# A hybrid decoder layer: more gathered expert rows ahead of the dense stage, one-hots on two engines, roots as exp(-ln/2)

### What is the reference?

```python
def rmsnorm(x, g):
    xf = x.astype(F32)
    y = xf * lax.rsqrt(jnp.mean(xf * xf, axis=-1, keepdims=True) + EPS)
    return (y * g.astype(F32)).astype(x.dtype)
...
    x = x + mixed @ lw['w_out']
    hx = rmsnorm(x, lw['norm_x'])
    ...
    x = x + ox.astype(x.dtype) @ lw['wo_x']
    hf = rmsnorm(x, lw['norm_ffn'])
...
# the expert layer, for a block of 128 tokens
        g = jax.nn.softmax(fs, axis=-1)
        act = jax.nn.gelu(jnp.einsum('td,thkd->thk', tb, u_tab[eid]).astype(F32), approximate=False)
        w = (g * act).astype(tb.dtype)
        return jnp.einsum('thk,thkd->td', w, v_tab[eid])
```

### What was edited?

Four things. The norms' and heads' roots: `Sqrt` on ScalarE with scale and reciprocal on VectorE become `Ln` (with scale and bias) and `Exp` (with -1/2) on ScalarE, with one table set loaded ahead. The lists of attention and of the state pairs are put in another order on all three engines, in the pairs of the first group above all. The rows ahead of the dense stage go from 100 to 181, and are spread in smaller portions. The one-hots: the plain half is made on ScalarE (`Abs`, then `Relu(1 - x)`), the weighted half on VectorE in one operation for each token, and the first 32 of 66 portions are made between the key searches.

```diff
         def norm_act(act, k, cols):
+            act.wait_ge(s_sqsum, DC // 2 + k)
+            hold(act, s_root, k)
+            act.activation(nrt[:, 0:cols], pst[:, 0, 0:cols], ACT.Ln, bias=eps, scale=1.0 / D).then_inc(s_var, 1)
             act.wait_ge(s_var, k + 1)
-            act.activation(nrt[:, 0:cols], nrt[:, 0:cols], ACT.Sqrt).then_inc(s_root, 1)
+            hold(act, s_h, DC * k)
+            act.activation(nrstd[:, 0:cols], nrt[:, 0:cols], ACT.Exp, scale=-0.5).then_inc(s_root, 1)
...
         def norm_dve(dve, o, k, src, dst, gain, cols):
-            dve.wait_ge(s_sqsum, DC // 2 + k)
-            dve.tensor_scalar(nrt[:, 0:cols], pst[:, 0, 0:cols], 1.0 / D, EPS, ALU.mult, ALU.add).then_inc(s_var, 1)
             dve.wait_ge(s_root, k + 1)
-            o.step(dve.reciprocal(nrstd[:, 0:cols], nrt[:, 0:cols]))
...
         def attention_dve(...)
...
                 dve.wait_ge(s_qkroot, 2 * G + j + 1)
-                o.step(dve.reciprocal(rt2[:, j, 0:cols], rt2[:, j, 0:cols]))
...
         def pairs_pe(...)
+            sampled = ssd and gi == 0
+            quarter(0, 0)
+            if sampled:
+                if s % (NP_ // 2):
+                    sample_turned(s - 1)
+                sample_rows()
+            quarter(0, 1)
+            if ssd:
+                broadcast()
+            quarter(0, 2)
+            if ssd:
+                turned()
+            quarter(0, 3)
+            quarter(1, 0)
+            if ssd:
+                states()
+            quarter(1, 1)
+            if sampled:
+                sample_max()
+            quarter(1, 2)
+            if sampled:
+                sample_shift()
+            if ssd:
+                outputs()
+            if sampled:
+                sample_sums()
+            quarter(1, 3)
+            if sampled:
+                sample_values()
...
         def pairs_dve(...)
+            if ssd and gi == 0:
+                if s % (NP_ // 2):
+                    sample_out(s - 1)
+                products(0)
+                inputs()
+                products(1)
+                gaps()
+                products(2)
+                decayed()
+                products(3)
+                sample_max()
+                carried()
+                sample_diag()
+                sample_state()
+                sample_shift()
+                sample_update()
+                sample_weights()
+                mixed()
+            elif ssd:
+                inputs()
+                rows_dve(dve, o, nrows[0])
+                gaps()
+                decayed()
+                rows_dve(dve, o, nrows[1])
+                carried()
+                rows_dve(dve, o, nrows[2])
+                mixed()
...
-        R_ATT, R_SSD, R_CROSS, R_WO = 4, 3, 1, 4
+        R_ATT, R_SSD, R_CROSS, R_WO = (1, 1, 1, 1, 2, 1), (2, 1, 2, 1), 2, 12
         R_OUT = tuple(1 + n % 2 for n in range(DC))
-        R_SEL = tuple(hd % 2 for hd in range(PH))
-        R_GATE = tuple(int(q % 8 == 7) for q in range(NQ))
+        R_SEL, R_GATE = 1, 1
...
-        def gates_dve(dve, o, q):
+        def highs_dve(dve, q):
...
-            o.step(dve.tensor_tensor(high, iota, value(0), ALU.is_equal))
-            o.last(dve.tensor_tensor(low, iota, value(1), ALU.is_equal))
-            o.step(dve.tensor_tensor(high, high, value(2), ALU.mult))
-            dve.sem_inc(s_hot, 1)
+            for i in range(4):
+                t = 4 * q + i
+                dve.tensor_scalar(hots[:, q % 2 * 2 + 1, i * P:(i + 1) * P], co("iota"), flat[:, 0, t:t + 1],
+                                  flat[:, 2, t:t + 1], ALU.is_equal, ALU.mult).then_inc(s_hot, 1)
+
+        def lows_act(act, q):
...
+            low = hots[:, q % 2 * 2, :]
+            for i in range(4):
+                t = 4 * q + i
+                act.activation(low[:, i * P:(i + 1) * P], co("iota"), ACT.Abs, bias=flat[:, 1, t:t + 1],
+                               scale=-1.0).then_inc(s_low, 1)
+            act.wait_ge(s_low, 5 * q + 4)
+            act.activation(low, low, ACT.Relu, bias=1.0, scale=-1.0).then_inc(s_low, 1)
...
         def experts_dve(dve, o):
             pick_dve(dve, o, 2, 2, sel[:, 0:2, :])
             for hd in range(PH):
                 o.renew()
                 later_keys(dve, o, hd)
-                rows_dve(dve, o, R_SEL[hd])
+                for q in range(NQ_HALF * hd // PH, NQ_HALF * (hd + 1) // PH):
+                    highs_dve(dve, q)
+                    if q % 2:
+                        rows_dve(dve, o, R_SEL)
             pick_dve(dve, o, 3, 3, sel[:, 2:4, :])
-            o.renew()
-            for q in range(NQ):
-                gates_dve(dve, o, q)
-                rows_dve(dve, o, R_GATE[q])
+            for q in range(NQ_HALF, NQ):
+                highs_dve(dve, q)
+                if q % 2:
+                    rows_dve(dve, o, R_GATE)
```

More of the change, by code:

```diff
@@ L36 @@
 EPS = 1e-6
+LN_EXP = "natural_log_exp_and_others"
 S_CONV = 4
@@ L503, in roots @@
                 for j in range(2):
+                    act.wait_ge(s_qksum, 2 * G + j + 1)
+                    act.activation(rt2[:, j, 0:cols], pst[:, j, 0:cols], ACT.Ln, bias=eps,
+                                   scale=1.0 / AD).then_inc(s_qkvar, 1)
+                for j in range(2):
                     act.wait_ge(s_qkvar, 2 * G + j + 1)
-                    act.activation(rt2[:, j, 0:cols], rt2[:, j, 0:cols], ACT.Sqrt).then_inc(s_qkroot, 1)
+                    act.activation(rt2[:, j, 0:cols], rt2[:, j, 0:cols], ACT.Exp, scale=-0.5).then_inc(s_qkroot, 1)
             if do_att:
@@ L519, in attention_act @@
             if do_att:
+                exps(1)
+            if do_proj:
+                copy_out(1)
+                squares(1)
+            if do_att:
                 copy_map(1)
@@ L544, in block @@
                 dve.tensor_scalar(negmax[:, :], negmax[:, :], -A_SCALE, None, ALU.mult).then_inc(s_shift, 1)
+                rows_dve(dve, o, rows[2 * b])
                 dve.wait_ge(s_exp, 2 * at_ + b + 1)
@@ L591, in attention_dve @@
                     dve.tensor_copy(vs[:, g, :], raw[:, 2, GT:TA]).then_inc(s_qs, 1)
-            rows_dve(dve, o, rows - rows // 4 - rows // 2)
+            rows_dve(dve, o, rows[5])
         def store_kv(eng, gi, g):
@@ L906, in quarter, with broadcast @@
                     project(pe, gi, "zx", i, j, H[gi], 4 * n, 4 * n + 4, cols)
[L908 to L917, removed]
+            def broadcast():
                 pe.wait_ge(s_pairs, S + 1)
@@ L938, in pairs_pe, with states @@
                 m.then_inc(s_xT, 1)
[L939 to L952, removed]
+            def states():
                 pe.wait_ge(s_xdec, S + 1)
-                if gi == 0:
-                    pe.wait_ge(s_a5, s + 1)
                 for b in range(NB):
@@ L958, in pairs_pe, with outputs @@
                 m.then_inc(s_state, 1)
[L959 to L966, removed]
+            def outputs():
                 pe.wait_ge(s_hst, S + 1)
@@ L978, in pairs_pe, with sample_rows @@
                 m.then_inc(s_y, 1)
[L979 to L982, removed]
+            def sample_rows():
+                hold(pe, s_opvc, s)
+                pe.wait_ge(s_qm, s + 1)
+                pe.wait_ge(s_rowc, 2 * g + 2)
+                for b in range(2):
+                    m = pe.matmul(pst[:, b, :], ones[0:TS, :], qmask[0:TS, b * 512:(b + 1) * 512], start=True, stop=True)
+                m.then_inc(s_qrow, 1)
@@ new lines, in sample_max, with sample_shift, sample_sums @@
+            def sample_max():
+                pe.wait_ge(s_gapd, 2 * S + 2)
+                pe.wait_ge(s_m1, s + 1)
+                pe.transpose(pst[0:16, 0, 0:P], m1, ident).then_inc(s_m1T, 1)
+            def sample_shift():
+                pe.wait_ge(s_mdiag, s + 1)
+                pe.matmul(pst[:, 0, P:P + 16], ones[0:16, :], mdiag[0:16, :], start=True, stop=True).then_inc(s_mrow, 1)
+            def sample_sums():
+                pe.wait_ge(s_pe5, s + 1)
+                pe.matmul(pst[:, 0, 192:256], ones, s5[:, 0:PAGES, :].rearrange("p a b -> p (a b)"),
+                          start=True, stop=True).then_inc(s_den, 1)
@@ new lines, in sample_values, with sample_turned @@
+            def sample_values():
+                pe.wait_ge(s_a5, s + 1)
+                for k in range(PAGES):
+                    pe.wait_ge(s_page[k], s * 32 + 32)
+                    for b in range(2):
+                        m = pe.matmul(pst[0:AH, b, :], a5[:, k, :], kv[:, k, b * 512:(b + 1) * 512],
+                                      start=(k == 0), stop=(k == PAGES - 1))
+                m.then_inc(s_opv, 1)
+            def sample_turned(k):
+                pe.wait_ge(s_opvc, k + 1)
+                pe.wait_ge(s_hst, k + 1)
@@ L992, in pairs_act @@
                 if gi == 0:
-                    hold(act, s_oT, s)
+                    hold(act, s_qrow, s)
                     act.activation(qmask[0:TS, :], qnat[0:TS, :], ACT.Copy,
@@ L1029, in pairs_act @@
```

(95 more changed lines are left out.)

219 lines of the change are left out of this document (87 added, 132 removed).

### What did one profiled run look like?

One profiled execution on the slowest core, in us unless ns is written; L12 is line 12 of the kernel. 1 busy time (PEld: TensorE's weight loads), 2 busy tenths in 40 slices (PEclk: granted clock), 3 DMA queues, 4 the chain that ended last, 5 costly groups with the idle time before them and its releaser, 6 DMA issues.

```text
span 3936.5 us, 41100 instructions
## 1 busy us (share of the span) xinstructions
PE 3546.1 (90%) x15837; PEld 2905.5 (74%) x15837; DVE 2500.9 (64%) x4048; ACT 535.7 (14%) x1049; POOL 804.8 (20%) x645
## 2 busy tenths in 40 slices
PE   8988887998988887978987799999998999999999
PEld 6765444876777676856776687887887887888887
DVE  4444655534877646657868589666665665666666
ACT  2232222021123322020123100000000000000000
POOL 0000110000011112210000244223323323322233
PEclk9988888987999899988998899999999999999999
DMA  4333545452367656854444799999999999999999
GB/s 168 124 122 123 182 165 182 147 169 93 120 252 257 221 187 231 334 220 150 160 172 182 286 368 369 415 414 409 408 414 376 414 414 397 406 414 417 415 405 379
DMA packets 217893, 1090.49 MB, mean 277 GB/s; under 512 B 23075, under 2 KB 64291, under 8 KB 112099
## 3 DMA queue, kind: packets, MB, share of 16 engines
q0 software_dynamic: 89680, 595.47, 38.5%
q1 hardware_dynamic: 125570, 475.09, 31.9%
q10 hardware_dynamic: 2448, 17.30, 1.1%
HBM read 1051.29 MB, written 36.47 MB: 276 GB/s over the span
## 4 chain that ended last, share of the span: by engine, by line
PE 65%; DVE 18%; DMA 7%; SPq 3%; issue 3%; ACT 3%; POOL 1%; DVEq 0%; ACTq 0%
PE pj L310 21%; PE pst L1943 17%; PE pj L1976 17%; SPq L2073 3%; DVE gs L1887 3%; DMA gs<-in_peer_v,arena 3%; DMA ring<-in_up 2%; PE pst L964 1%; DMA gs<-in_peer_u,arena 1%; DVE arena L561 1%; DVE arena L1040 1%; DVE arena L1041 1%; DVE acc L1895 1%; PE pj L1573 1%; DVE arena L2017 1%
## 5 line engine op out<-in xcount | busy, mean ns | idle before, releaser
L1943 PE MATMUL pst<-hb,ring 128*128 128x264 f32 x4096 | 946.4, 391 | 36.1 <-DMA ring<-in_up 33.2
L1976 PE MATMUL pj<-arena,ring 128*128 128x264 f32 x4096 | 935.5, 388 | 26.9 <-DVE arena L1966 13.1
L1943 PEld LDWEIGHTS pst<-hb,ring 128*128 128x128 f32 x4096 | 787.2, 193 | 176.1 <-DMA ring<-in_up 36.7
L1976 PEld LDWEIGHTS pj<-arena,ring 128*128 128x128 f32 x4096 | 782.7, 191 | 162.6 <-DVE arena L1966 13.3
L1895 DVE SCALAR_TENSOR_TENSOR acc<-gs,arena,acc 128x2048 f32<-128x2048 f32 x256 | 601.6, 2350 | 215.9 <-DMA gs<-in_peer_v,arena 209.8
L1928 POOL DMA_INDIRECT gs<-in_peer_u,arena x256 | 378.1, 1477 | 1545.3 <-DVE arena L1887 1342.8
L1887 DVE CUSTOM_DVE_ANT_0 gs<-gs,hnat 128x2048 f32<-128x2048 f32 x256 | 586.3, 2290 | 123.6 <-DMA gs<-in_peer_u,arena 108.8
L310 PE MATMUL pj<-hb,ring 128*128 128x256 f32 x2048 | 482.5, 392 | 8.9 <-DVE hb L265 7.8
L1928 POOL DMA_INDIRECT gs<-in_peer_v,arena x256 | 346.1, 1352 | 699.2 <-DVE acc L1895 651.9
L310 PE MATMUL pj<-gs,ring 128*128 128x264 f32 x1792 | 457.4, 410 | 7.1 <-DVE gs L265 5.7
L310 PEld LDWEIGHTS pj<-hb,ring 128*128 128x128 f32 x2048 | 396.4, 197 | 73.3 <-issue 15.9
(11 more groups left out here) (418 smaller groups left out, 2690.3 us busy)
## 6 DMA issues: line engine op xcount, KB each, us to landing
ring<-in_w SPq DMA_DIRECT2D x160, 1024.0 KB, 4.8
ring<-in_up SPq DMA_DIRECT2D x128, 1024.0 KB, 9.9
ring<-in_down SPq DMA_DIRECT2D x256, 512.0 KB, 10.7
xb<-in_cache_k POOLq DMA_DIRECT2D x32, 512.0 KB, 5.3
xb<-in_cache_v POOLq DMA_DIRECT2D x32, 512.0 KB, 3.5
gates<-mix ACTq DMA_DIRECT2D x16, 1024.0 KB, 3.9
mix<-gates SPq DMA_DIRECT2D x16, 1024.0 KB, 21.0
arena<-in_state_ssm POOLq DMA_DIRECT2D x8, 512.0 KB, 9.6
```

What stands on the lines that cost most here:

```text
L1943: m = pe.matmul(pst[:, j % 2, 0:TD], ring[:, j % 2, c * P:(c + 1) * P], hb[:, c, :], start=(c == 0), stop=(c == DC - 1))
L1976: m = pe.matmul(sums(n), value_tile(n)[:, k * P:(k + 1) * P], wt[:, r % SLOTS * EG + k, :], start=(k == 0), stop=(k == EG - 1))
```

### How fast was the old version?

| | |
|---|---|
| time, median of 3 | 3930.68 us (3927.41 to 3939.23) |
| profiled execution | 3938.14 us, its span 3936.5 us |
| TensorE busy | 3546.1 us (90%) |
| VectorE busy | 2500.9 us (64%) |
| ScalarE busy | 535.7 us (14%) |
| granted TensorE clock, mean | 0.94 |

### What was expected?

TensorE's in-order stream was taken to set the end nearly everywhere. Gains of 70 + 70 + 30 + 20 + 25 less 18 made about 197 us; the forecast was 3745 us, a little short of that sum, range 3670 to 3825.

### Faster or slower?

The edit saved 1.4% of the run time.

The changed kernel takes 3878.73 us (median of 4 runs, 3875.68 to 3881.56) against 3932.18 us of the kernel before in the same comparison: a ratio of 0.9863, 95% interval 0.9844 to 0.9881. It is faster by 53 us, less than a third of the 186 us that were forecast, and outside the range of 3670 to 3825.

The account below looks back on a forecast made before the run.

Parts of the forecast that it names:

- the state pairs of the first group: First token group's state pairs, 314 to 670 us: 70 us off 356, with the sample chain between the chunk's steps.
- the one-hots: One-hot stage, 2010 to 2212 us: shorter VectorE operations and an earlier start, less added rows, take 70 us off.
- attention: The two attention stages: reciprocals of 1.77 us and table loads go, 30 us off.
- the dense stage: Dense stage, 2212 to 3810 us: 81 rows fewer relieve a saturated DMA; 25 us off 33 us of up-tile waits.
- the cost of the extra rows beside the second group: Rows moved ahead: 18 us back in the output projection; DMA load in second-group attention leaves the forecast short of the sum.
- VectorE's 216 us would become the floor: First group's state pairs: with the sample chain between the chunk's steps, VectorE's 216 us of work bounds the stage.
- the 47 us wait ahead of the transposes: State pairs: TensorE's single wait before the transposes, put at 46.8 us summed over the two groups.
- The estimate of 0.2 us for VectorE's short operations: One-hots: 264 short VectorE operations at 0.2 us each, about 55 us, replace 136 us of longer ones.
- the 48 us that the forecast gave back for 21 more rows: One-hot stage: twenty-one more rows at 2.29 us each give 48 us of the gain back.
- 18 us for the rows at the output of cross attention: Output projection: 12 rows of 2.29 us slow it, giving 18 us back.
- The forecast's way to a slower end: Second group's attention and pairs: late rows hold VectorE and TensorE, 1.5 us for each of 181; 3960 us, slower 0.03.
- The norms and cross attention: Norms and cross attention: reciprocals of 1.77 us and table loads go, 20 us off.

### Why was the prediction wrong?

The sign was right, the size was not: 3745 us was forecast, 3878.7 measured. Two of the six terms of the sum failed outright: the state pairs of the first group, where 70 us were forecast and none came, and the one-hots, where 70 us were forecast as a gain and 37 were lost. Two came out larger (attention 50 for 30, the dense stage 57 for 25), and the cost of the extra rows beside the second group was put too low.

**What made the kernel faster.** The main cause that the runs show is the roots as exp(-ln/2) in the attention heads: with scale, `Sqrt` and reciprocal put back there alone, the kernel took 3945.5 us, 67 more than the whole change and 14 more than the kernel before. The new roots take about 46 us off VectorE's list in the second group's attention (250.5 to 204.1), which is most of what three more rows to a head fill (24 x 2.29 = 55 us), and they end the table loads between `Sqrt` and `Exp` (44 loads of 1.28 us in the kernel after, 101 before); which of the two weighs more was not tried. The Trainium skill, on the page ScalarE: Activation LUTs, section Table sets: the hidden batching unit, says that `Exp` and `Sqrt` are in different sets, and that one set holds both `Exp` and `Ln`; this trace agrees, with no load left on the heads' lines, where there were 33. The forecast took 30 us off the two attention stages; they lost 49.6. The dense stage lost more, 57 us, but what the moved rows gain there they lose again beside the second group, as said below. Not all of the 49.6 is the roots: in the first group, which has no rows, the old roots cost 10.6 us of the 29.3 gained, and the new order and the first norms, which were not tried alone, have the rest.

**The first group's state pairs: 70 us forecast, none measured.** The step that failed was that with the sample chain between the chunk's steps, VectorE's 216 us would become the floor. The stage with its preparation took 404.7 us before and 405.8 after, and VectorE's list was not the bound in it. The sample's products, weights, values, copies and row broadcast go round through VectorE, TensorE and ScalarE once for each of eight pairs, and the next round's broadcast stands behind the last one's values in the same PSUM tile and in ScalarE's list. From the first pair's value matmul to the eighth's it took 281.8 us before and 281.6 after, 38 us for most rounds. The new order took away the 47 us wait ahead of the transposes that the forecast leaned on (all of it in this stage, not spread over both groups as it said), and put others on the same round: TensorE's wait for the weights (22.5 us) and for the states (16 us), and VectorE's for the turned values (47 us). With only the update of the sample states moved behind the weights, and VectorE's list as long as before that move (214 us against 213), the seven rounds took 267.6 us, the stage without its preparation 330.3 us instead of 346.0, and the kernel 3855.6. That a wait goes away beside an engine with time to spare is no proof of a gain: the round that the wait was part of has to get shorter.

**The one-hots: 70 us forecast as a gain, 37 lost.** The estimate of 0.2 us for VectorE's short operations is shown by no run: they took 356 ns as a mean (1.11 us for four in a row), and the trace of the kernel before had a VectorE operation on 128 x 128 at 343 ns. But that did not matter, and neither did the 48 us that the forecast gave back for 21 more rows: with all 33 rows out of the stage it stayed at 356.8 us, against 357.2 with them. What failed is the step that counted only VectorE: the plain half went to ScalarE, and ScalarE's list was left out of the sum. Four `Abs`, a `Relu` and the copy of the gates take 2.65 us for a portion of four tokens, where VectorE's three operations took 2.1 before. With two buffers between the engines the portions run one after the other, and stand still through each block of matmuls for an up tile, 7 to 9 us. Two more runs say so. With ScalarE's plain halves left out beyond the first two portions the stage fell to 311 us, with all 33 rows in place. With the old one-hots put back alone it was 322.7 us, and the kernel 3846.0, 33 us faster than the change. The lower clock in that stage adds to the loss but does not set the pace: ScalarE began a portion every 2.65 us both where TensorE's matmuls of a portion took 1.05 us and where they took 2.05. For ScalarE's half the Trainium skill has a figure on the page ScalarE: Activation LUTs, section What ACT_TABLE_LOAD costs: about 280 ns plus 0.833 ns for each element, when the bias is a pointer operand. That makes 387 ns for 128 elements as an estimate, and the trace has 387 as the mean of 264. Four in a row take 1.24 us, less than four times 387 ns.

**The dense stage: 25 us forecast, 57 measured.** The mechanism was right, the term too small. Only the waits for up tiles were counted, and only in part; all of TensorE's waits there went from 60 us (33 for up tiles, 13 and 6 for VectorE, 7 for down tiles) to 10. The stage is now 7424 matmuls of 222 ns, 1652 us, and 15 us of rest. With 412 rows it took 1721.6 us beside the rest of the change, with 364 1675.7, with 352 1669.4, with 331 1666.9: the first 48 of the 81 rows made 46 of the 55 us.

**The rows beside the second group: 29 us allowed, 44 measured.** The sum has 18 us for the rows at the output of cross attention, and these came out as 17. For the rows in the second group's attention and pairs it has no term; the forecast only stops 11 us short of its own sum (3745 against 3930.7 - 197 = 3733.7) because they load the DMA. With 100 rows ahead again the attention got 10 us shorter and the pairs 16, 27 for the 11 allowed. The dense stage became 55 us longer in the same run, and the kernel took 3881.0 us, the same as with 181 rows within the intervals. So moving the rows, as they were placed, is worth nothing that these runs can show. The forecast's way to a slower end, rows that hold up VectorE and TensorE there, is the right mechanism at a smaller price: 1.5 us for each row was its figure, and the runs show 0.4 us for each of the 24 rows added in attention and 0.7 for each of the 24 in the pairs. Its 3960 us also goes with the 104 rows that stand in these two stages (156 us on top of the other terms without the pairs), not with the 181 it names (272 us).

**The norms and cross attention: 20 us forecast.** The stages of output projection, cross attention and key heads lost 6.7, 2.6, 2.7 and, with the old number of rows, 8.5 us: 20.5. The size held; that it is the norms was not tried alone.

The runs don't add up to the outcome exactly, because the parts lean on each other: the roots are worth 67 us with 181 rows, and what they are worth with 100 was not tried.

### What carries over to other kernels?

When work moves from one engine to another, sum up the list of the engine that receives it, portion by portion, and not only that of the one that is relieved. Where a stage goes round through several engines with one buffer, measure the period of the round before and after; a wait that goes away is a gain only if that period falls. And price rows that are moved out of a saturated stage at the place they are moved to: a gain of 55 us there was a cost of 44 us here.

### What did the runs show of the hardware?

- TensorE's clock followed the one-hots, whose portions go from ScalarE and VectorE to TensorE and back to ScalarE. In the second half of the one-hots the granted clock was 0.69: the eight matmul records of a portion took 1.05 us right after the block of matmuls for an up tile and 2.05 us from the third portion on, which is the step between its two levels, 2.4 and 1.2 GHz, after waits of 1.5 us ahead of the portions. The next block for an up tile then took 8.6 us instead of 7.12. So the one-hots also made the work that they wait for longer: 103 us of TensorE there against 79 with ScalarE's plain halves left out.
- A VectorE operation on 128 x 128 with two per-partition scalars took 356 ns as a mean, and four in a row 1.11 us. The weighted half had taken two operations on 128 x 512, 0.69 us each: doing both steps in one operation for each token saved 0.27 us a portion, although it takes four operations in place of two.
- TensorE's wait for up tiles went with the DMA share of the dense stage, and not in proportion to it: 33 us at a share of 1.00 (402 GB/s), 8 at 0.97, 4 at 0.96, 1 at 0.93 (364 GB/s).
